# Two chained transformer blocks on one core: 238 products of the identity by itself are taken out of TensorE's waits

## The chip, the cores and the metric

The kernel runs on one core of one Trainium2 chip. The metric is device time in microseconds (us) of that core. Five engines work side by side, each on its own instruction stream: TensorE (PE, with its weight loads PEld), VectorE (DVE), ScalarE (ACT), GpSimd (POOL) and SyncE (SP), which issues the weight loads from memory. They meet only at semaphores.

## The reference

Two blocks follow each other on 256 tokens of width 1024 (with 256 context tokens beside them in the first block). Cut to what matters:

```python
def reference(x, c, ctx, c_ctx, ...):
    x = first_block(...)     # adaLN terms; even mixer: spatial gating + differential attention;
                             # odd mixer: latent attention; each  h + gate * (mix @ w_out); final rms_norm
    return second_block(x, ...)

def second_block(x, ...):
    for layer in range(2):
        # layer 0: gated linear attention + a delta-rule recurrence; layer 1: sparse attention (top 64 keys)
        x = layer_norm(DN_ALPHA * x + mix)
        x = layer_norm(DN_ALPHA * x + peer_ffn(x))   # 128*128 experts, 8 heads, top 16 each
    return x
```

None of the products that the change concerns enters any of these values.

## The kernel before

All activations are kept feature-major in SBUF as 8 chunks of 128 features (KC = 8). Every projection goes through `project`: weights arrive in a ring of four slots of 1 MB (`feed` issues them in a fixed order, `plan`, each into the slot that came free), and each slot is used in four parts (`Split`). ACT rounds a part to `w_hi` (L366), POOL or DVE takes the remainder `w_lo` (L375), and TensorE multiplies three ways (`w_hi` by `xn_hi`, `w_hi` by `xn_lo`, `w_lo` by `xn_hi`; L465). `Ahead` has the four parts of the first slot of the next projection rounded in the block before it.

The program is a row of `nc.Block()` stages; every engine waits at the end of a stage until all have ended it. Ahead of most projections stands a norm: TensorE sums the squares (L783, L913, L1786), DVE and ACT take the root and scale the 8 chunks, ACT rounds them, DVE takes the remainder, and TensorE starts part p of the first weights once chunks 2p and 2p+1 are ready (`wait_chunk`).

`hum(pe, bank, n)` (L267 to L270) puts n products of the identity matrix by itself (bf16, 512 columns) on TensorE, into a PSUM bank that holds nothing at that time. Its callers, in order of the program:

- `modulation`, the first stage (L614): TensorE sums eight weight slots with `modulate` (L580) and turns the sums in pairs with `turn_sums` (L587); DVE adds the bias (`turn_two`, L606) and goes on scaling. Behind the sums j = 5, 6 and 7 stand 4 products each.
- `project` with a norm (L437): between the norm's sums and the first part. 8 in the even projection of layer 0, 48 in the odd projection of layer 1, 24 in each of the three projections behind a `LayerNorm` (queries of the first expert layer, sparse attention, queries of the second expert layer).
- `alone` (L871): 54, in the stage of the final norm of the first block, ahead of the recurrent projection.
- `to_feature_major` with `project_next` (L1017): 10 behind the transposes (L1013), twice: ahead of the output projection of the even mixer and of that of the recurrent mixer.
- `chunk_matrices` (L2131): 8 at the end of the stage, ahead of the inversion (`invert`, L2197).
- `recurrent_finish` (L2414): 16, behind a wait for DVE's reciprocal (`sums.centred`); DVE's last instruction of this stage is L2446. The stage behind it is the `to_feature_major` above.

Of the kernel before, what the change touches and what calls it, by code (L numbers as in the profile page):

```python
# [28 lines left out]
BF16 = mybir.dt.bfloat16  # L29
# [5 lines left out]
P = 128  # L35
# [138 lines left out]
def spread(ap, axis, n):  # L174

    a = ap.unsqueeze(axis)
    shape = list(a.shape)
    shape[axis] = n
    return a.broadcast_to(shape)


class Core:
# [81 lines left out]
        act.wait_ge(self.radicand, self.answered)  # L264
        act.activation(x, x, ACT.Sqrt).then_inc(self.rooted, 1)  # L265

    def hum(self, pe, bank, n):  # L267
        x = self.ident[:, :].bitcast(BF16)
        for _ in range(n):
            pe.matmul(bank[:, :].rearrange("p (a b) -> p a b", a=2), x[:, 0:P], spread(x, 1, 2), start=True, stop=True)  # L270

    def begin(self):
        self.taken_before = self.taken

# [133 lines left out]
def project(k, x, tokens, widths, outs, store, owner, low_on="pool", norm=None, loads=(), beside=None, between=None):  # L408
# [8 lines left out]
    n = len(widths)  # L417
    loaded = k.sem(f"loaded{k.taken}") if loads else None
    with nc.Block() as block:
        k.begin()  # L420
        split = Split(k, widths, between=between)
        counts, seen = [], dict(k.ndrained)
        for b in range(n):
            for i in range(len(outs(b))):
                seen[owner(b, i)] += 1
            counts.append(dict(seen))
        k.ndrained.update(seen)
        if between:
            between.counts = counts
        if beside:  # L430
            beside.begin(counts, loaded, 16 * len(loads))

        @block.tensor
        def _(pe):
            if norm:
                norm.tensor(pe)
                k.hum(pe, k.bank[0], norm.hum)  # L437
            for b in range(n):
                if b >= 2:

                    for name in ("act", "dve"):
                        pe.wait_ge(k.drained[name], counts[b - 2][name])
                if between:
                    between.tensor(pe, b)
                if beside:
                    beside.tensor(pe, b)
                for part in range(PARTS):
                    w = split.parts(pe, PARTS * b + part)
                    if norm and b == 0:
                        norm.wait_chunk(pe, KC // PARTS * (part + 1) - 1)  # L450
                    for i, (kind, arg) in enumerate(outs(b)):
                        bank = k.bank[4 * (b % 2) + i]
                        groups = [(0, widths[b])] if kind == "token" else arg
                        for j, (f0, f1) in enumerate(groups):
                            for c in range(KC // PARTS):
                                cc = KC // PARTS * part + c
                                for q, (wp, xp) in enumerate(((0, 0), (0, 1), (1, 0))):
                                    if kind == "token":
                                        out, lhs, rhs = bank[:, 0:f1], x[xp][:, cc, arg * P:arg * P + P], w[wp][:, c, :]
                                    else:  # L460
                                        out, lhs, rhs = bank[0:f1 - f0, j * tokens:(j + 1) * tokens], w[wp][:, c, f0:f1], x[xp][:, cc, 0:tokens]

                                    mm = pe.matmul(out, lhs, rhs, start=(j == 0 and cc == 0 and q == 0),  # L465
                                                   stop=(cc == KC - 1 and q == 2), skip_group_check=True)
                    split.done(mm)
            if between:
                between.finish(pe)
            if beside:  # L470
                beside.tensor(pe, n)

        def program(name, eng):

            act, low = name == "act", name == low_on
            if norm and act:
                norm.squares(eng)
            for b in range(-1, n):
                for h in range(PARTS * (b + 1), PARTS * (b + 2)):
                    if h < PARTS * n and act:  # L480
                        split.high(eng, h)
                    if h < PARTS * n and low:
                        split.low(eng, h)
                if norm and b == -1 and name != "pool":
                    (norm.scalar if act else norm.vector)(eng)
                if b >= 0 and name != "pool":
                    for i in range(len(outs(b))):
                        if owner(b, i) == name:
                            split.wait_done(eng, PARTS * b + PARTS - 1)
                            store(name, eng, b, i, k.bank[4 * (b % 2) + i]).then_inc(k.drained[name], 1)  # L490
                if between and b >= 0 and name == "dve":
                    between.vector(eng, b)
                if beside and b >= 0:
                    {"act": beside.scalar, "dve": beside.vector, "pool": beside.gpsimd}[name](eng, b)

        @block.scalar
        def _(act):
            program("act", act)

        @block.vector  # L500
        def _(dve):
            program("dve", dve)

        @block.gpsimd
        def _(pool):
            program("pool", pool)

        @block.sync
        def _(sync):
            for dst, src in loads:  # L510
                sync.dma_start(dst, src).then_inc(loaded, 16)
            k.feed(sync, n + (len(between.own) if between else 0))
            if loads:
                sync.wait_ge(loaded, 16 * len(loads))
# [53 lines left out]
FRONT = 8  # L568
# [45 lines left out]
def modulation(k, rms):  # L614
# [5 lines left out]
    with nc.Block() as block:  # L620
# [4 lines left out]
        ahead = Ahead(k)  # L625
# [16 lines left out]
        @block.tensor  # L642
        def _(pe):
            pe.wait_ge(ready, 2)

            def turn(q):
                pe.wait_ge(k.mod_kept, q + 1)
                turn_sums(k, pe, k.bank[5 + q % 2], rows, 2)

            for j, slot in enumerate(slots):  # L650
                modulate(k, pe, slot, 30 - 2 * (j % 2), k.bank[(0, 1, 3, 4)[j // 2]][:, 0:WB], j % 2 == 0, j % 2 == 1)
                if j == 3:
                    for c in range(4):
                        pe.wait_ge(k.dve.sem, folded[c])
                        rms.sum(pe, c, 4)
                if j % 2 and j > 1:
                    turn(j // 2 - 1)
                if j > FRONT // 2:
                    k.hum(pe, k.bank[2], 4)
            turn(3)  # L660

        @block.vector
# [103 lines left out]
class RmsNorm:  # L766
# [3 lines left out]
    def __init__(self, k, layer, tokens, rstd, early, out=None, work=None):  # L770
        self.k, self.layer, self.tokens, self.out, self.work, self.early = k, layer, tokens, out, work, early
        self.squared, self.summed, self.scaled, self.rounded, self.ready = (
            k.sem(f"{s}_{layer}") for s in ("squared", "summed", "scaled", "rounded", "normed"))
        self.rstd = rstd[:, 0:tokens]
        self.hum = {0: 8, 1: 48, None: 54}[layer]

    def square(self, act, c):
        act.activation(self.work[:, c, 0:self.tokens], self.k.h[:, c, 0:self.tokens], ACT.Square).then_inc(self.squared, 1)
# [83 lines left out]
def alone(k, norm):  # L862

    with k.nc.Block() as block:
        k.begin()
        ahead = Ahead(k)

        @block.tensor
        def _(pe):
            norm.tensor(pe)  # L870
            k.hum(pe, k.bank[0], norm.hum)  # L871

        @block.gpsimd
        def _(pool):
            ahead.low(pool)

        @block.scalar
        def _(act):
            norm.squares(act)
            ahead.high(act)  # L880
            norm.scalar(act)

        @block.vector
        def _(dve):
            norm.vector(dve)

        @block.sync
        def _(sync):
            k.feed(sync, 0)
# [100 lines left out]
def to_feature_major(k, jobs, name, project_next=False):  # L990
# [6 lines left out]
    with nc.Block() as block:  # L997
        k.begin()
        ahead = Ahead(k) if project_next else None
# [7 lines left out]
        @block.tensor  # L1007
        def _(pe):
            for n, (sources, _) in enumerate(jobs):
                fills.wait_free(pe, n)  # L1010
                for j, s in enumerate(sources):
                    w = s.shape[1]
                    mm = pe.transpose(fills.bank(n)[0:w, j * P:j * P + P], s, k.ident[:, :])  # L1013
                fills.fill(mm)
            if ahead:
                fills.wait_free(pe, len(jobs))
                k.hum(pe, fills.bank(len(jobs)), 10)  # L1017

        @block.scalar
        def _(act):  # L1020
# [746 lines left out]
class LayerNorm:  # L1767


    def __init__(self, k, g, b, name, work, totalled):  # L1770
# [4 lines left out]
            k.ln_sems = [k.sem(s) for s in ("ln_summed", "ln_centred", "ln_squared", "ln_scaled", "ln_rounded", "ln_ready")]  # L1775
        self.summed, self.centred, self.squared, self.scaled, self.rounded, self.ready = k.ln_sems
        self.before, self.chunks = k.norms, KC * k.norms
        self.hum = 24
        k.norms += 1

    def tensor(self, pe):
# [299 lines left out]
def chunk_matrices(k, b, mask):  # L2081
# [13 lines left out]
    with nc.Block() as block:  # L2095
# [23 lines left out]
        def _(pe):  # L2119
            for n, ((dst, left, right, _, heads), m, g) in enumerate(jobs):  # L2120
# [6 lines left out]
                        mm = pe.matmul(fills.bank(n)[w * c:w * c + w, j * w:j * w + w], b[left][r, j, t], b[right][r, j, t],  # L2127
                                       start=True, stop=True)
                fills.fill(mm)
            fills.wait_free(pe, len(jobs))  # L2130
            k.hum(pe, fills.bank(len(jobs)), 8)  # L2131

        @block.vector
        def _(dve):
# [268 lines left out]
def recurrent_finish(k, b, sums, mix):  # L2403
# [4 lines left out]
    with nc.Block() as block:  # L2408
        k.begin()

        @block.tensor
        def _(pe):
            pe.wait_ge(sums.centred, 3)
            k.hum(pe, k.bank[0], 16)  # L2414

        @block.scalar
        def _(act):
# [1218 lines left out]
```

## Time and profile before

| | us |
|---|---|
| median of 3 runs | 2538.09 |
| lowest and highest of them | 2537.19, 2538.4 |
| the profiled execution, its own time | 2540.84 |
| its span, first to last instruction | 2539.1 |
| TensorE (PE) busy in it | 2404.1 (95%) |
| DVE, ACT, POOL busy | 1640.1 (65%), 1310.7 (52%), 597.5 (24%) |

The span and the rows are of the one profiled execution; the runs were timed without a profile. Two thirds of the span, from about 800 to 1580 and from about 1745 to 2525, are the two expert layers. PEclk is the clock that TensorE was granted, in shares of its full 2.4 GHz; 0.5 is 1.2 GHz. The mean over the span was 0.984.

### The profile page before, as it was taken

The page shows a single profiled execution, that of the slowest core. Times are in us where ns is not written, and L with a number is a line of the kernel's source. Part 1 is how long each engine was busy: PE and PEld are TensorE (multiplying, and loading weights), DVE is VectorE, ACT ScalarE, POOL GpSimd, SP SyncE. Part 2 cuts the span into 40 slices and gives each one's busy share as a digit, 9 for nine tenths or more (in the row PEclk, how much of TensorE's full clock was granted, in tenths as well). Part 3 has the DMA queues.
Part 4 walks back from the last instruction along what each step waited for, and adds up shares of the span by engine and source line. Part 5 has one row for each costly group of instructions (what it writes and reads, how often), then busy time and mean ns, then how long its engine had stood idle before and what let it go on. Part 6 is the DMA issues. An engine that isn't in the chain of part 4 may idle for free. (4 is left out here: it accounts for less than half of the span.)

```text
span 2539.1 us, 61096 instructions
## 1 busy us (share of the span) xinstructions
PE 2404.1 (95%) x22840; PEld 2268.0 (89%) x22840; DVE 1640.1 (65%) x3412; ACT 1310.7 (52%) x2403; POOL 597.5 (24%) x484
## 2 busy tenths in 40 slices
PE   5999788999989999999999999879999999999998
PEld 3998567578978999999999999768999999999997
DVE  3032643535445967778888666665967778888666
ACT  3322643456346665555445554556666555445554
POOL 0335134158336930000000000636920000000000
PEclk8999999999999999999999999989999999999999
DMA  8554023043123555444444554324555444444552
GB/s 277 160 173 150 17 63 108 28 129 123 44 67 129 190 188 181 164 163 159 166 164 164 189 190 157 126 76 134 188 192 168 164 165 166 166 165 165 185 194 84
DMA packets 153875, 373.31 MB, mean 147 GB/s; under 512 B 8920, under 2 KB 102888, under 8 KB 137232
## 3 DMA queue, kind: packets, MB, share of 16 engines
q1 hardware_dynamic: 151232, 369.27, 43.3%
q10 hardware_dynamic: 2512, 2.24, 0.3%
q8 instruction: 88, 1.44, 0.2%
q14 instruction: 43, 0.35, 0.0%
HBM read 370.44 MB, written 1.05 MB: 146 GB/s over the span
## 5 line engine op out<-in xcount | busy, mean ns | idle before, releaser
L3027 ACT ACTIVATE w_hi<-ring 128x512 fp32r<-128x512 f32 x1024 | 641.8, 632 | 674.0 <-PE bank L3082 360.4
L3033 DVE TENSOR_TENSOR w_lo<-ring,w_hi 128x512 fp32r<-128x512 f32 x864 | 589.2, 690 | 330.5 <-ACT w_hi L3027 323.6
L3082 PE MATMUL bank<-hidden_hi,w_hi 128*128 128x256 f32 x2048 | 574.9, 281 | 1.4 <-ACT hidden_hi L3165 1.4
L3064 PE MATMUL bank<-x_hi,w_hi 128*128 128x256 f32 x2048 | 575.4, 281 | 0.2
L3082 PE MATMUL bank<-hidden_hi,w_lo 128*128 128x256 f32 x2048 | 573.1, 280 | 0.0
L3064 PE MATMUL bank<-x_hi,w_lo 128*128 128x256 f32 x2048 | 572.3, 279 | 0.0
L3064 PE MATMUL bank<-x_lo,w_hi 128*128 128x256 f32 x2048 | 571.0, 279 | 0.0
L3082 PE MATMUL bank<-hidden_lo,w_hi 128*128 128x256 f32 x2048 | 570.2, 278 | 0.0
L375 POOL TENSOR_TENSOR w_lo<-ring,w_hi 128x512 fp32r<-128x512 f32 (+3 forms) x260 | 338.6, 1321 | 663.5 <-ACT w_hi L366 655.0
L3082 PEld LDWEIGHTS bank<-hidden_hi,w_hi 128*128 128x128 f32 x2048 | 385.1, 188 | 1.6 <-issue 1.6
L3064 PEld LDWEIGHTS bank<-x_hi,w_hi 128*128 128x128 f32 x2048 | 385.0, 188 | 0.8 <-ACT w_hi L3027 0.6
L3082 PEld LDWEIGHTS bank<-hidden_lo,w_hi 128*128 128x128 f32 x2048 | 385.1, 188 | 0.0
L3064 PEld LDWEIGHTS bank<-x_lo,w_hi 128*128 128x128 f32 x2048 | 385.1, 188 | 0.0
L3064 PEld LDWEIGHTS bank<-x_hi,w_lo 128*128 128x128 f32 x2048 | 384.8, 188 | 0.0
L3082 PEld LDWEIGHTS bank<-hidden_hi,w_lo 128*128 128x128 f32 x2048 | 384.8, 188 | 0.0
L366 ACT ACTIVATE w_hi<-ring 128x512 fp32r<-128x512 f32 (+2 forms) x264 | 157.2, 614 | 285.2 <-PE bank L465 273.6
L3429 POOL MEMSET small<- 128x128 f32 x2 | 0.4, 207 | 949.6 <-DVE hidden L3324 949.6
L3033 POOL TENSOR_TENSOR w_lo<-ring,w_hi 128x512 fp32r<-128x512 f32 x160 | 203.3, 1301 | 33.5 <-ACT w_hi L3027 30.5
L465 PE MATMUL bank<-w_hi,xn_hi 128*128 128x256 f32 (+1 forms) x496 | 141.9, 286 | 4.5 <-DVE xn_lo L856 4.0
L465 PE MATMUL bank<-w_lo,xn_hi 128*128 128x256 f32 (+1 forms) x496 | 139.7, 282 | 0.0
L465 PE MATMUL bank<-w_hi,xn_lo 128*128 128x256 f32 (+1 forms) x496 | 139.4, 281 | 0.0
L3317 DVE TENSOR_TENSOR small<-small 128x1536 bf16<-128x1536 bf16 x128 | 121.8, 952 | 0.0
(518 smaller groups left out, 3966.5 us busy)
## 6 DMA issues: line engine op xcount, KB each, us to landing
ring<-in_peer_uT SPq DMA_DIRECT2D x128, 1024.0 KB, 4.9
ring<-in_peer_v SPq DMA_DIRECT2D x128, 1024.0 KB, 4.8
ring<-in_even_w_in SPq DMA_DIRECT2D x26, 1024.0 KB, 5.4
ring<-in_ada_w SPq DMA_DIRECT2D x24, 1024.0 KB, 7.8
ring<-in_odd_w_in SPq DMA_DIRECT2D x12, 1024.0 KB, 5.3
ring<-in_even_w_out SPq DMA_DIRECT2D x8, 1024.0 KB, 5.7
ring<-in_odd_w_out SPq DMA_DIRECT2D x8, 1024.0 KB, 5.2
ring<-in_peer_w_q SPq DMA_DIRECT2D x8, 1024.0 KB, 5.1
```

The source lines that it names most:

```text
L366: act.activation(k.hi[g % PARTS][:, 0:n], src, ACT.Copy).then_inc(k.hi_ready, 1)
L375: eng.tensor_tensor(k.lo[g % PARTS][:, 0:n], src, k.hi[g % PARTS][:, 0:n].bitcast(F32), ALU.subtract).then_inc(k.lo_ready, 1)
L465: mm = pe.matmul(out, lhs, rhs, start=(j == 0 and cc == 0 and q == 0), stop=(cc == KC - 1 and q == 2), skip_group_check=True)
L3027: act.activation(k.hi[q][:, :], k.ring[slot][:, q * PART:q * PART + PART], ACT.Copy).then_inc(k.hi_ready, 1)
L3033: eng.tensor_tensor(k.lo[q][:, :], k.ring[slot][:, q * PART:q * PART + PART], k.hi[q][:, :].bitcast(F32), ALU.subtract).then_inc(k.lo_read ...
L3064: mm = pe.matmul(k.bank[s][:, j * T:j * T + T], a[q][:, w], b[:, cc, :], start=(cc == 0 and n == 0), stop=(cc == KC - 1 and n == 2))
L3082: mm = pe.matmul(out, a[q][:, w], b[:, j, :], start=first and cc % 2 == 0 and n == 0, stop=last and cc % 2 == 1 and n == 2, skip_group_che ...
L3317: dve.tensor_tensor(right, spread(hot, 2, 3), spread(self.gateT[:, at, :, :], 3, HALF_J // 2), ALU.mult).then_inc(self.ready, 1)
L3429: pool.memset(self.k.ones, 1.0).then_inc(self.ones_ready, 1)
```

## The change

`hum` and its seven calls go, and with them the counts that the norms held. Nothing else is edited.

```diff
-    def hum(self, pe, bank, n):
-        x = self.ident[:, :].bitcast(BF16)
-        for _ in range(n):
-            pe.matmul(bank[:, :].rearrange("p (a b) -> p a b", a=2), x[:, 0:P], spread(x, 1, 2), start=True, stop=True)
...
@@ project
             if norm:
                 norm.tensor(pe)
-                k.hum(pe, k.bank[0], norm.hum)
@@ modulation
                     turn(j // 2 - 1)
-                if j > FRONT // 2:
-                    k.hum(pe, k.bank[2], 4)
             turn(3)
@@ RmsNorm
-        self.hum = {0: 8, 1: 48, None: 54}[layer]
@@ alone
             norm.tensor(pe)
-            k.hum(pe, k.bank[0], norm.hum)
@@ to_feature_major
                 fills.fill(mm)
-            if ahead:
-                fills.wait_free(pe, len(jobs))
-                k.hum(pe, fills.bank(len(jobs)), 10)
@@ LayerNorm
-        self.hum = 24
@@ chunk_matrices
                 fills.fill(mm)
-            fills.wait_free(pe, len(jobs))
-            k.hum(pe, fills.bank(len(jobs)), 8)
@@ recurrent_finish
             pe.wait_ge(sums.centred, 3)
-            k.hum(pe, k.bank[0], 16)
```

## Rows read from the trace of the kernel before

**Rows 1.** The page: busy shares, and the granted clock in 40 slices of the span.

```profile
PE 2404.1 (95%) x22840; PEld 2268.0 (89%) x22840; DVE 1640.1 (65%) x3412; ACT 1310.7 (52%) x2403; POOL 597.5 (24%) x484
...
PEclk8999999999999999999999999989999999999999
```

**Rows 2.** Windows: stretch, its us, busy us (instructions) by engine, PEclk, DMA share, GB/s.

```profile
36.00:42.80 6.80, 5.34 (x26) 2.16 (x27) 5.14 (x12) 6.10 (x12) 0.00 (x0) 0.50 0.59 190
...
49.70:56.40 6.70, 4.16 (x12) 2.15 (x13) 4.90 (x8) 4.58 (x9) 0.00 (x0) 0.50 0.48 151
...
295.40:302.20 6.80, 2.64 (x13) 2.67 (x14) 2.83 (x6) 3.62 (x8) 1.90 (x2) 0.50 0.01 2
...
541.50:579.20 37.70, 37.36 (x288) 34.23 (x288) 16.55 (x21) 25.42 (x50) 23.39 (x20) 1.00 0.58 174
```

**Rows 3.** The same view of three later stretches.

```profile
722.10:728.90 6.80, 3.44 (x9) 1.24 (x10) 5.35 (x8) 4.59 (x11) 0.16 (x1) 0.50 0.00 0
...
737.30:760.30 23.00, 23.00 (x193) 23.00 (x194) 9.19 (x9) 7.61 (x12) 17.23 (x12) 1.00 0.51 161
...
1722.20:1725.50 3.30, 3.20 (x15) 3.12 (x15) 2.35 (x7) 3.17 (x9) 0.12 (x1) 0.50 0.00 0
```

**Rows 4.** Timeline of the first stage: start, length, engine, line, [idle before it <- releaser].

```profile
37.46 1.01 PE L587 MATMUL bank<-modsel,mod_rows 128*128 128x4 f32 x4 [4.63 <-DVE mod_rows L671]
...
38.34 1.87 PE L270 MATMUL bank<-ident 128*128 128x512 bf16 x4
...
40.13 1.94 PE L580 MATMUL bank<-ring,cond_parts 128*32 128x256 f32 x16
...
42.00 1.43 PE L270 MATMUL bank<-ident 128*128 128x512 bf16 x4
...
44.36 0.61 PE L587 MATMUL bank<-modsel,mod_rows 128*128 128x4 f32 x4
...
45.01 0.23 DVE L606 TENSOR_TENSOR mod<-bank,cols 128x4 f32<-128x4 f32 x2 [3.33 <-PE bank L587]
...
52.24 3.57 PE L270 MATMUL bank<-ident 128*128 128x512 bf16 x8 [3.40 <-PEq L620]
...
55.25 0.77 PE L465 MATMUL bank<-w_hi,xn_hi 128*128 128x256 f32 x1
```

**Rows 5.** Timeline of the end of the recurrent output stage.

```profile
725.46 5.32 PE L270 MATMUL bank<-ident 128*128 128x512 bf16 x16 [6.66 <-DVE small L2439]
...
727.95 1.23 DVE L2446 TENSOR_TENSOR mix<-mix,matrices 128x1024 f32<-128x1024 f32 x1
...
731.07 1.61 PE L1013 MATMUL bank<-ident,mix 128*128 128x128 f32 x13 [0.30 <-PEq L2408]
```

**Rows 6.** Timeline of PE, turning stage and output projection of the even mixer.

```profile
299.56 4.99 PE L1013 MATMUL bank<-ident,mix 128*128 128x128 f32 x32 [5.16 <-PEq L1216]
...
304.38 2.32 PE L270 MATMUL bank<-ident 128*128 128x512 bf16 x10
307.95 0.47 PE L465 MATMUL bank<-mixT_hi,w_hi 128*128 128x512 f32 x1 [1.25 <-PEq L997]
```

**Rows 7.** Timeline of PE at the end of the stage ahead of the inversion.

```profile
658.12 1.90 PE L270 MATMUL bank<-ident 128*128 128x512 bf16 x8
```

**Rows 8.** Timeline of PE, queries of the second expert layer.

```profile
1720.67 0.35 PE L465 MATMUL bank<-x_hi,w_hi 128*128 128x256 f32 x1 [2.28 <-DVE x_lo L1832]
...
1722.76 0.41 PE L465 MATMUL bank<-x_lo,w_hi 128*128 128x256 f32 x1
...
1724.90 0.41 PE L465 MATMUL bank<-x_hi,w_lo 128*128 128x256 f32 x1
```

**Rows 9.** Timeline of PE, queries of the first expert layer, first product of two parts.

```profile
774.60 0.36 PE L465 MATMUL bank<-x_hi,w_hi 128*128 128x256 f32 x1 [1.78 <-DVE x_lo L1832]
...
776.34 0.35 PE L465 MATMUL bank<-x_hi,w_hi 128*128 128x256 f32 x1
```

**Rows 10.** Timeline of PE, second part of the odd projection.

```profile
372.80 0.36 PE L465 MATMUL bank<-w_hi,xn_hi 128*128 128x256 f32 x1 [1.34 <-DVE xn_lo L856]
```

**Rows 11.** Timeline of PE, second part of the sparse projection.

```profile
1591.20 0.31 PE L465 MATMUL bank<-x_hi,w_hi 128*72 128x256 f32 x1 [0.84 <-DVE x_lo L1832]
```

## The prediction, written before the result was known

> **What bounds the kernel now.** I read the page first: TensorE is busy in 95% of the span, the next engine, DVE, in 65% [rows 1]. So where TensorE works without a gap, whatever lengthens its products lengthens the span, and whatever stands in its queue ahead of useful work delays it. The row of the granted clock shows where the clock is less than full: slices of less than 9 tenths stand at the start and at one slice about 1650 to 1710 us, and the mean over the span was 0.984. The windows then show what one such place looks like: 1.2 GHz in the whole of 36.0 to 42.8, 49.7 to 56.4 and 295.4 to 302.2 [rows 2], and in 722.1 to 728.9 and 1722.2 to 1725.5 [rows 3]. Each of these comes with a wait: TensorE had been idle for 4.63, 3.40, 5.16, 6.66 and 2.28 us near it [rows 4 to 6, 8]. The reader is to see that the two long expert layers are not among them, and that the question is decided in some ten places of a few microseconds. The timelines of those places come last; they tell who was waiting for the identity products, and whether the work behind them could have gone faster.
>
> Two prices are needed everywhere. At 1.2 GHz a product of a projection follows the one before it after 0.214 us (10 steps from 1722.76 to 1724.90) [rows 8]; at 2.4 GHz after 0.119 us (23.00 us for 193) [rows 3]. A stretch of dense products at half clock thus loses 1 - 0.119/0.214 = 0.44 of its length. How long does half clock last once TensorE works again? From 37.46 to 42.8, 5.3 us; from 52.24 to 56.4, 4.2 us; from 299.56 to 302.2, 2.6 us; from 725.46 to 728.9, 3.4 us [rows 2 to 6]. I take the mean, 3.9 us, and keep 2.6 and 5.3 as the ends. A dense start at half clock then loses 1.7 us (1.1 to 2.3).
>
> **The change, place by place: what is gained.** In three places useful work stands behind the products.
>
> (a) The first stage. DVE waits 3.33 us for a turning of sums, until 45.01 [rows 4]. Ahead of that turning TensorE runs 4 products at 38.34 and 4 more at 42.00. Without them: turning at 37.46, 0.88 us on (to 38.34) the seventh sum, at half clock 1.87 us (40.13 to 42.00), then the eighth, 1.87 us, then the turning at 42.08, which takes 1.01 us at half clock. DVE goes on at 43.1 instead of 45.01, 1.9 us earlier. The last turning, now at half clock too, takes 1.01 instead of 0.61 us [rows 4]: 1.5 us are left (1.0 to 1.9).
>
> (b) The even projection. Its first part needs chunks 0 and 1 and the weights rounded ahead, and both were finished in the stage before (the code orders them there), so the 8 products from 52.24 to 55.25 [rows 4] only stand in the way: 3.0 us. Before, the projection also ran from 55.25 to 56.4 at half clock, 1.15 x 0.44 = 0.5 us lost. After, it starts at half clock for 3.9 us and loses 1.7. Gain 3.0 + 0.5 - 1.7 = 1.8 us (1.2 to 2.4).
>
> (c) The recurrent output. DVE's last instruction ends at 727.95 + 1.23 = 729.2, but the 16 products, half of them at half clock, run to 730.8, and the next stage begins 0.30 us later, at 731.07 [rows 5]. It could begin near 729.5: 1.5 us (1.4 to 1.6). Of the other nine sets I count nothing as in the way; the 8 ahead of the inversion are the closest to it (at most 0.3, the gap at such a stage's end).
>
> Gains: 1.5 + 1.8 + 1.5 = 4.8 us.
>
> **What is lost.** Everywhere else TensorE now starts after an idle stretch.
>
> (d) Recurrent projection: idle where 54 products ran, then dense, 37.36 of 37.70 us busy [rows 2]. 1.7 us (1.1 to 2.3).
>
> (e) Recurrent output projection: dense, 23.00 of 23.00 us [rows 3]. The transposes ahead of it no longer raise the clock for good, as TensorE waits again between them and 737.3. 1.7 us (1.1 to 2.3). The transposes themselves, slower at half clock, are hidden by the four roundings that ACT has to do ahead of its copies; uncovered they would cost up to 1.4 us (32 of them took 4.99 us, half of it at 1.2 GHz, 13 took 1.61 us [rows 5, 6]).
>
> (f) Even output projection: idle from about 304.5 to 307.95, 3.4 us [rows 6]. Nearest rows: after 2.28 us of waiting the clock fell at 1722.2 for 3.3 us [rows 3, 8], after 1.78 us it did not [rows 9]. I take a fall with chance 0.8 and the price of that row, 3.3 x 0.44 = 1.45: 1.2 us (0 to 2.3).
>
> (g) Inversion: about 2 us idle [rows 7], between those two rows: an even chance, 0.7 us (0 to 2.3).
>
> (h) Queries of the first expert layer: a part of 12 products begins every 1.74 us (774.60 to 776.34) [rows 9], so some slack. In 3.9 us half clock does 3.9/0.214 = 18 products; full clock does two parts in 3.48 us and 3.5 products more, 27.5: 9.5 x 0.119 = 1.1 us (0.8 to 1.7).
>
> (i) Queries of the second one: the trace shows this loss already. The clock was half from 1722.2 to 1725.5 in spite of 24 identity products [rows 3, 8]. Paid 1.0, to be paid 1.1: 0.1 us (-0.2 to 0.7).
>
> (j) Odd projection: TensorE waits 1.34 us for DVE between parts of 12 products [rows 10]; half clock makes a part 12 x (0.214 - 0.119) = 1.1 us longer, which that wait hides. Nothing, as three such parts outlast 5.3 us (0 to 0.5). (k) Sparse projection: parts of 6, 0.84 us of waiting [rows 11] against 0.6 us. Nothing if the clock rises during them; if it rises only in the dense work behind them, 1.7. I take 0.3.
>
> Losses: 1.7 + 1.7 + 1.2 + 0.7 + 1.1 + 0.1 + 0.3 = 6.8 us. Net 6.8 - 4.8 = +2.0 us. The profiled span of 2539.1 becomes 2541.1 and that execution's own 2540.84 becomes 2542.8. It ran 2.75 us above the median of the timed runs, so the median, 2538.09, becomes 2540.1. That is 0.08%; about 0.2%, 5.1 us, is what can be told from no change.
>
> The Trainium skill (TensorE: Matmul & The Clock Gate, the section "HAM oscillation") speaks against this change: idle between bursts lets the clock fall, and it books "cold-penalty (extra wall vs warm)" as throttled time times (1 - 1.2/2.4), half of it. The rows show 0.44, and they show waits that would hide it, which that sum does not look at. By the page's rule every slow stretch is charged in full, the odd and the sparse projection too: about 2.0 us at each of (d), (e), (h), (j), (k) instead of my 4.8 in all. That is the third rival below.
>
> **The rivals.** First, slower: half clock lasts longer at each restart, as the longest stretch in which TensorE worked through it, 6.8 us [rows 2]. For it speaks that the windows show such a stretch with 5.34 us busy; against it, that the other three rises came sooner. Then (d), (e) cost 3.0 each, (f) 2.4, (g) 1.5, (h) 2.4, (i) 1.4, (k) 1.0, together 14.7, and (b) gains 0.5 instead of 1.8, so gains are 3.5: +11.2, or 2549.3 us. Each microsecond beyond 3.9 costs about 3 us over all places, so from 4.9 us on it decides.
>
> Second, faster: the late starts are swallowed by waits that follow. After 579.2 TensorE waits again (its dense stretch ends there [rows 2]); the stages behind (h) and (i) may do the same. If (d), (h), (i) vanish there and the clock does not fall at (f) and (g), only (e) is left: 1.7 - 4.8 = -3.1, or 2535.0 us. Against it: the other engines' work there follows TensorE's own consumption of weight parts, so it would move with it. The extreme of it, a clock that never falls, leaves all gains and returns the 1.0 us of (i): 2532.3.
>
> Third, slower: nothing is hidden, and (h), (j), (k) lose 1.7 each as dense work does, (i) 0.3. Losses 5 x 1.7 + 1.2 + 0.7 + 0.3 = 10.7, net +5.9, or 2544.0 us. Against it stand the waits of 1.34 and 0.84 us inside these starts [rows 10, 11].
>
> **How the numbers follow.** Forecast 0.67; longer half clock 0.12; losses swallowed 0.15 (of it 0.04 for a clock that hardly falls); nothing hidden 0.06. Slower by over 0.2% (above 2543.2) needs the first or the third rival: 0.17 with a part of the latter left out. Faster (below 2533.0) needs the extreme of the second: 0.04. The remaining 0.79 is no difference. The range goes down to 2535.0, the second rival, and up to 2544.5, past the third; it leaves out most of the first and the extreme of the second.
>
> **What would show it.** In the profile after: DVE's wait before the third L606 shrinks from 3.33 to about 1.4 us; the first L465 follows its stage's start at once; the first transposes behind the recurrent output follow the end of L2446 after some 0.3 us instead of 1.9. PEclk reads 0.5 for 2.6 to 5.3 us after the first products at (d), (e), (h), and parts there start later by the sums above, while the parts of (j) and (k) keep their pitch. The expert layers keep their length. I am wrong if half clock persists into the second slot of a projection, if L465 of the even projection still starts late (then something else held it), or if the expert layers change.

## The result, and the profile after

| | us |
|---|---|
| before, median of 7 runs (2537.19 to 2540.5) | 2538.4 |
| after, median of 7 runs (2541.91 to 2547.64) | 2546.0 |
| ratio, 95% interval | 1.0025 [1.0016, 1.0034] |
| after, profiled execution: own time, span | 2543.88, 2542.1 |

By the ratio the change costs 6.3 us (4.1 to 8.6), three times the forecast's 2.0. The median lies above the range that was given, whose upper end is +6.4 us; so the interval reaches into the range and does not hold the forecast.

The page of the kernel after, busy shares and granted clock in 40 slices, against [rows 1]:

```profile
PE 2366.9 (93%) x22602; PEld 2261.8 (89%) x22602; DVE 1638.3 (64%) x3412; ACT 1309.7 (52%) x2403; POOL 596.2 (23%) x484
...
PEclk8999889989989999999999999889999999999999
```

TensorE is busy 37 us less, and the clock is below full in seven slices instead of two. The windows of after, in stretches that read half clock, against [rows 2, 3]:

```profile
44.10:54.20 10.10, 6.16 (x28) 6.10 (x29) 6.38 (x13) 6.83 (x13) 0.00 (x0) 0.50 0.64 215
242.10:245.40 3.30, 3.30 (x18) 3.30 (x17) 1.38 (x2) 1.19 (x3) 0.00 (x0) 0.50 0.02 5
252.30:259.10 6.80, 6.03 (x16) 2.44 (x16) 5.02 (x13) 4.04 (x12) 0.43 (x1) 0.50 0.00 0
...
532.20:545.80 13.60, 3.63 (x17) 3.67 (x18) 7.67 (x17) 6.44 (x18) 0.96 (x2) 0.50 0.09 19
...
740.40:743.70 3.30, 3.30 (x18) 3.30 (x17) 0.00 (x0) 0.84 (x2) 1.29 (x1) 0.50 0.87 300
778.00:784.70 6.70, 6.12 (x29) 6.15 (x30) 4.23 (x11) 5.71 (x13) 1.28 (x1) 0.50 0.21 87
1590.40:1600.50 10.10, 7.79 (x34) 6.77 (x35) 5.41 (x14) 8.16 (x19) 3.50 (x3) 0.50 0.08 28
```

What the reader is to see: the time at half clock is not the price. From 532.2 to 545.8 TensorE worked for 3.63 of 13.60 us, and by the table below 1.7 us were lost; from 778.0 to 784.7 it worked for 6.12 of 6.70 us, and 2.1 us were lost. And 242.1 to 259.1 lies in two stages that the diff does not touch.

The first stage after, timeline (line 581 was 587, 600 was 606, 459 was 465), against [rows 4]:

```profile
36.45 0.61 PE L581 MATMUL bank<-modsel,mod_rows 128*128 128x4 f32 x4 [4.63 <-DVE mod_rows L663]
...
41.14 0.23 DVE L600 TENSOR_TENSOR mod<-bank,cols 128x4 f32<-128x4 f32 x2 [0.52 <-PE bank L581]
...
45.42 0.23 DVE L600 TENSOR_TENSOR mod<-bank,cols 128x4 f32<-128x4 f32 x2 [0.51 <-PE bank L581]
...
49.06 0.55 PE L459 MATMUL bank<-w_hi,xn_hi 128*128 128x256 f32 x1 [3.68 <-PEq L614]
```

DVE's wait of 3.33 us is 0.52, less than the forecast's 1.4: the turning at 36.45 took 0.61 us, at full clock (half clock began at 37.2 here), where before's took 1.01 at half, so a part of this gain is the execution's. The even projection starts as its stage does, at 49.06 instead of 55.25. The end of the recurrent output, against [rows 5]:

```profile
731.27 1.23 DVE L2429 TENSOR_TENSOR mix<-mix,matrices 128x1024 f32<-128x1024 f32 x1
732.82 1.51 PE L1003 MATMUL bank<-ident,mix 128*128 128x128 f32 x6 [10.71 <-PEq L2392]
```

The transposes follow DVE's end (731.27 + 1.23) by 0.3 us, not 1.9. All three gains are where they were forecast.

TensorE does the same other 22602 products in both kernels, in the same order. So each product's start in one profile can be set against its start in the other, and the lead or lag read off stage by stage. From before to after, in us (negative is earlier):

| place | lag grows from, to | change | forecast |
|---|---|---|---|
| first stage (a) | -1.3, -3.2 | -1.9 | -1.5 |
| even projection's start (b) | -3.2, -4.6 | -1.4 | -1.8 |
| waits near 243 and 253 | -4.6, -1.2 | +3.4 | 0 |
| even output projection and its transposes (f) | -1.3, 0.3 | +1.6 | +1.2 |
| odd projection (j) | 0.3, 0.3 | 0.0 | 0 |
| recurrent projection (d) | 0.5, 2.2 | +1.7 | +1.7 |
| inversion (g) | 1.7, 3.2 | +1.5 | +0.7 |
| recurrent output's end (c) | 3.3, 1.9 | -1.5 | -1.5 |
| recurrent output projection (e) | 1.8, 3.3 | +1.5 | +1.7 |
| sums of squares behind it | 3.3, 4.0 | +0.7 | 0 |
| queries, first expert layer (h) | 4.0, 6.1 | +2.1 | +1.1 |
| sparse projection (k) | 2.8, 3.8 | +0.9 | +0.3 |
| queries, second expert layer (i) | 4.3, 4.7 | +0.4 | +0.1 |

The places add up to +9.0. The spans differ by 3.0 only, since both expert layers, which the diff leaves alone, were 3.3 and 1.7 us shorter in this profile, the first stages 1.0 to 1.3 shorter before the first edited line mattered, and smaller differences of either sign make up the rest. The first expert layer's middle (the same product at 830.0 to that at 1574.1 before) took 744.0 us in the profile of before, 740.8 in that of after, and between 741.4 and 745.1 in the others of this study: that is the execution, not the change. The timed ratio, over many executions, is the better measure of the sum, and the lag table, of one execution each, of the places.

### The profile page after: what moved, and what is told of

Its sections match the earlier page's. It is cut to its first block and busy times, and to the rows that moved or that the text cites. A ratio compares the mean times of both kernels' runs of the same rounds, so it can differ in the third digit from the quotient of the medians.

```text
span 2542.1 us, 60621 instructions
## 1 busy us (share of the span) xinstructions
PE 2366.9 (93%) x22602; PEld 2261.8 (89%) x22602; DVE 1638.3 (64%) x3412; ACT 1309.7 (52%) x2403; POOL 596.2 (23%) x484
## 5 line engine op out<-in xcount | busy, mean ns | idle before, releaser
L459 PE MATMUL bank<-x_hi,w_hi 128*128 128x256 f32 (+4 forms) x288 | 87.7, 305 | 40.7 <-DVE x_lo L1818 20.1
```

## The experiments

Lags below are read as in the table, each kernel's one profile against that of before. Before was timed again beside each group of kernels, and its medians differ a little, so ratios are given.

**The sets in the way, and the others.** e1_front takes out the sets that the forecast counted as gains, e2_cover all the others (eight sets, where the recorded texts say nine).

```diff
 e1_front
-                if j > FRONT // 2:
-                    k.hum(pe, k.bank[2], 4)
...
-        self.hum = {0: 8, 1: 48, None: 54}[layer]
+        self.hum = {0: 0, 1: 48, None: 54}[layer]
...
-            k.hum(pe, k.bank[0], 16)
 e2_cover
-        self.hum = {0: 8, 1: 48, None: 54}[layer]
+        self.hum = {0: 8, 1: 0, None: 0}[layer]
...
-        self.hum = 24
+        self.hum = 0
...
-                k.hum(pe, fills.bank(len(jobs)), 10)
...
-            k.hum(pe, fills.bank(len(jobs)), 8)
```

> The kernel before without the 12 products of the first stage, the 8 ahead of the even projection and the 16 of the recurrent output; all others stay. If these three sets stood in the way of useful work, as the forecast has it, the time is 4.7 us shorter than before (the trace after shows 1.9 + 1.4 + 1.5 us at these places): about 2533.5, a ratio of 0.998. Rival: they kept the clock up for work that comes later (the stretch from 240 to 260 us read half clock in the trace after, 3.4 us lost, and full clock in that of before), so that only 1 us or nothing is gained, and this profile shows half clock there too.

Measured: ratio 1.0003 [0.9994, 1.0012]. The gain of 4.7 us is not there: the rival held. The 1.5 us of (c) alone lie at the very end of the interval. In its profile the even projection leads by 4.0 us at 64 us, 3.3 of it at (a) and (b) as forecast, but by 0.6 at 261. The 3.4 us lost between are those of after.

> The kernel before without the other nine sets (48, 54, three times 24, twice 10, 8 ahead of the inversion and nothing else); the 12, the 8 and the 16 that e1_front takes out stay. By the forecast's own prices +6.8 us (2545.2). By the places read off the trace after: 1.5 each for the even output, the recurrent and the recurrent output projection, 1.8 inversion, 2.1 + 0.4 + 0.95 for the three starts behind a layer norm, 0 for the odd projection: +9.8 us (2548.2). Rival of e1_front: with the first 12 and 8 kept, the stretch from 240 to 260 reads full clock as in the trace before.

Measured: ratio 1.0049 [1.0036, 1.0062], +12.4 us (9.1 to 15.7). The interval holds the 9.8 of the places and not the 6.8 of the forecast's prices; the lag is 8.7 us as the second expert layer begins. Two places cost more here than in after: (e) 2.8 instead of 1.5, as half clock lasted 6.0 us from its first product, and (c), where the 16 products that stay took 6.03 us, all at half clock, instead of 5.32, and so lose 0.7. What one set is worth depends on which others stay.

**A second profile of before.** The kernel is unedited.

> The kernel before, unedited, for a second profile of the same program. If the falls of the clock in stretches that the change leaves alone (240 to 260, the sums of squares ahead of the expert layers) and the pace in the expert layers are a matter of the execution, this profile differs from the first of before by some us there: the first expert layer, 3.3 us longer in the first profile than in that of after, may come out shorter. If they belong to the program, all half-clock stretches come where they did and the layers take the same time. The ratio is 1.000 by both.

Measured: ratio 1.0000 [0.9991, 1.0009]; span 2538.4. The same program read half clock at 255.4 to 258.6, where the first profile of before read full clock, and lost 0.6 us there. Its first stages were 2.2 us shorter up to 45 us, its first expert layer's middle as long (744.1), the second's 1.7 longer. So from execution to execution a fall of the clock can come or stay away, and stages differ by 2 us; a loss of 3.4 near 250 is outside of that, as the next runs show.

**The three sets behind the layer norms.**

```diff
-        self.hum = 24
+        self.hum = 0
```

> The kernel before without the three sets of 24 behind the layer norms alone. By the forecast's prices (half clock for 3.9 us at each start, part of it hidden) +1.1 + 0.1 + 0.3 = +1.5 us. If starts that are fed part by part stay at half clock longer (the trace after: 6.2, 5.3 and 8.2 us from the first product on), 2.1 + 0.4 + 0.95 = +3.5 us, with half clock of over 5 us at each of the three. Rival: the clock falls in these waits even with 24 products, as it did once in the trace before, and nothing changes.

Measured: ratio 1.0015 [1.0006, 1.0024], +3.8 us (1.5 to 6.1). Half clock lasted 5.2, 8.0 and 5.2 us from the first product on; the lags grew by 1.7, 0.8 and 0.4 there. That agrees with the 3.5 us by the places of after, and the interval leaves the forecast's 1.5 at its very end.

**The two waits near 243 and 253.** TensorE waits there 1.9 us for DVE's last sum of `Deferred` and 3.3 us for the first exponentials of the differential attention. The first differences, PE timelines; before:

```profile
244.51 0.60 PE L587 MATMUL bank<-modsel,mod_rows 128*128 128x32 f32 x4 [1.91 <-DVE mod_rows L759]
...
250.71 1.99 PE L1228 MATMUL bank<-kT,qT 64*128 64x512 f32 x8 [1.05 <-PEq L997]
...
255.95 1.13 PE L1228 MATMUL bank<-kT,qT 64*128 64x512 f32 x4 [3.26 <-ACT prob L1272]
...
257.79 1.13 PE L1228 MATMUL bank<-kT,qT 64*128 64x512 f32 x4
```

and after (line 1215 was 1228):

```profile
239.96 0.60 PE L581 MATMUL bank<-modsel,mod_rows 128*128 128x32 f32 x4 [1.91 <-DVE mod_rows L751]
...
247.82 1.99 PE L1215 MATMUL bank<-kT,qT 64*128 64x512 f32 x8 [1.05 <-PEq L987]
...
253.07 2.08 PE L1215 MATMUL bank<-kT,qT 64*128 64x512 f32 x4 [3.26 <-ACT prob L1259]
...
256.12 2.08 PE L1215 MATMUL bank<-kT,qT 64*128 64x512 f32 x4
```

The waits for DVE and for ACT are the same 1.91 and 3.26 us; what follows the second takes 2.08 instead of 1.13. Three kernels put products into these two waits: e7_front_fill (on top of e1_front), e8_front_fill_ln28 (24 made 28 as well) and e11_after_fill (on top of after).

```diff
             pe.wait_ge(k.drained[name], self.counts[12][name])
+        k.hum(pe, k.bank[1], 7)
         pe.wait_ge(k.mod_kept, 4 + LATE)
...
+                if u == 1:
+                    k.hum(pe, k.bank[2], 13)
                 if u + 1 < n_units:
                     scores(u + 1)
 e8_front_fill_ln28, e5_front_ln28
-        self.hum = 24
+        self.hum = 28
```

> e1_front (without the 12, the 8 and the 16) with 7 products of the identity put into TensorE's wait ahead of the last turning of sums near 243 us and 13 into its wait of 3.3 us for the first exponentials near 253 us. If e1_front's gain was given back because the clock falls in these two waits once the program comes to them earlier, the stretch from 240 to 262 us now reads full clock, costs 3.4 us less than in e1_front, and the time is 3 to 5 us under before: ratio 0.998 to 0.999. Rival: the falls there are a matter of the execution and the gain is lost in the noise of other stages; then this kernel is within 0.05% of e1_front.

Measured: ratio 0.9982 [0.9972, 0.9992], 4.6 us faster than before (2.0 to 7.1), where e1_front gained nothing that shows. Its profile, PE timeline and windows:

```profile
249.01 2.98 PE L270 MATMUL bank<-ident 128*128 128x512 bf16 x13
252.34 1.13 PE L1227 MATMUL bank<-kT,qT 64*128 64x512 f32 x4 [0.35 <-ACT prob L1273]
254.17 1.13 PE L1227 MATMUL bank<-kT,qT 64*128 64x512 f32 x4
```

```profile
240.00:262.00 22.00, 18.48 (x110) 10.90 (x108) 16.85 (x37) 12.63 (x31) 4.94 (x4) 1.00 0.00 1
```

Full clock throughout, 1.13 us again.

> e7_front_fill with 28 in place of 24 products behind the layer norms, so that they end about 1 us nearer to the first product of the projection. Where the clock falls in these waits in spite of 24 (the trace before: 1.0 us at the queries of the second expert layer), it should stay full: up to 1.0 us less than e7_front_fill, with no half clock in the first parts behind the three norms. Rival: the clock falls there because the products of the projection come in parts with waits between, whatever the wait ahead holds; then it equals e7_front_fill.

Measured: ratio 0.9980 [0.9970, 0.9990]. No half clock at the three starts in its profile; e7_front_fill read it for 3.4 us at two of them. The intervals of the two kernels overlap almost wholly, so whether the four extra products help the time stays open. Both beat before and after.

> e1_front with 28 in place of 24 products behind the layer norms, without the 20 products of e7_front_fill near 243 and 253 us. A second profile of a program that comes to 240 us about 4 us earlier: if the falls there go with that, it reads half clock twice between 240 and 262 us and loses about 3.4 us there, as e1_front and the kernel after did; if they are a matter of the execution, it loses 0 to 0.7 us as the four profiles with the first 20 products do. Time between e1_front's 2539.9 and 1 us less.

Measured: ratio 1.0001 [0.9992, 1.0011]. It lost 2.8 us more in this stretch than e3_repeat, like e1_front and after.

> The kernel after with nothing but 7 products of the identity in the wait near 243 us and 13 in that near 253 us. If the forecast failed mainly because the gain ahead of the even projection is given back in these two waits, this kernel is about 3.4 us faster than after: near +3 us over before (ratio 1.001), and reads full clock from 240 to 262 us. If what failed is the prices at the later starts alone, it stays within 1 us of after (ratio 1.0025).

Measured: ratio 1.0011 [1.0002, 1.0020], +2.8 us (0.5 to 5.1) where after has +6.3. The stretch takes 16.95 us again. By the two middles, twenty products in two waits that the change did not touch return more than half of its loss; the intervals of the two ratios overlap, so the size is the profile's 3.3 us rather than the timing's.

**Why there.** Two kernels move only the time at which the program comes to these waits: products in the middle of the even projection, where TensorE has no wait.

```diff
+        if b == 4:
+            k.hum(pe, k.bank[1], 12)      # e10_late6: 6
         for i, j in enumerate(self.at.get(b, ())):
             modulate(k, pe, self.slots[j], 30 - 2 * j, self.bank(b, i), True, True)
```

> e1_front with 12 products of the identity (2.6 us) inside the even projection, at its fifth slot, where TensorE has no wait. They warm nothing, they only make the program come to 243 us as late as with the products of before. If the falls at 243 and 253 us depend on when the program arrives there, they are gone or short as in the profiles with the first 20 products (0 to 0.7 us lost from 240 to 262); if the first 20 products prevented them in some other way, the stretch loses about 3.4 us as in e1_front.

> e1_front with 6 such products (1.3 us) at the same place. By the theory of arrival the loss from 240 to 262 us is neither certain nor excluded: it changes with the delay, and may take a value that neither kernel showed. By the rival it is 3.4 us again.

Measured: 1.0003 [0.9993, 1.0013] and 1.0005 [0.9993, 1.0016]; the timing alone does not tell the two theories apart, the profiles do. In the table, "turning" is the start of the turning of sums near 243, "values" that of the first product with the values (`proj`, `pT`), both from the timelines, and "us" the time between. "Rise" is the end of the last half clock ahead of them, which lies in the even projection; from there to the turning the clock is full, and "since" is the time between.

```
kernel               rise   turning  since   values     us
before               56.48   244.51  188.0   261.42  16.91
e3_repeat            53.95   242.18  188.2   259.70  17.52
e2_cover             54.47   242.80  188.3   260.34  17.54
e4_ln                55.79   243.98  188.2   261.50  17.52
e9_late12            54.64   242.80  188.2   260.32  17.52
e10_late6            55.92   242.62  186.7   260.98  18.36
e6_dense             57.56   243.55  186.0   263.65  20.10
after                54.30   239.96  185.7   260.23  20.27
e1_front             54.98   240.52  185.5   260.80  20.28
e5_front_ln28        55.88   241.29  185.4   261.64  20.35
with products in the two waits:
e8_front_fill_ln28   53.88   239.53  185.7   256.48  16.95
e11_after_fill       55.74   241.12  185.4   258.07  16.95
e7_front_fill        55.53   240.86  185.3   257.80  16.94
```

Four kernels without the 12 and the 8 products, neither delayed nor filled (after, e1_front, e5_front_ln28 and e6_dense, which comes below) lose 3.2 to 3.4 us against before. Delayed by 2.6 us, such a kernel takes 17.52, as the kernels with those products do; delayed by half of that, a value of its own. It is not the time in the span that decides: e6_dense comes to the turning at 243.55, later than three of the kernels that lose 0.6 us at most, and loses 3.2. The time since the clock last rose sorts all ten: 188.0 to 188.3 us, 0 to 0.6 lost; 186.7, 1.5; 185.4 to 186.0, 3.2 to 3.4. With the 8 products the rise came 0.7 to 1.2 us after the first product of the even projection, without them 4.6 to 5.7 us after it, so that more of the projection was done by then and the waits followed the rise sooner. From e6_dense:

```profile
57.60:245.20 187.60, 184.84 (x1650) 174.19 (x1650) 36.42 (x86) 48.65 (x91) 84.97 (x76) 1.00 0.51 163
245.30:248.70 3.40, 3.40 (x19) 3.40 (x17) 0.95 (x2) 1.19 (x2) 0.00 (x0) 0.50 0.02 5
255.60:262.30 6.70, 5.64 (x15) 2.30 (x16) 4.92 (x13) 4.33 (x13) 0.72 (x1) 0.50 0.00 0
```

The windows show where the clock is half, in e9_late12:

```profile
242.50:255.90 13.40, 7.81 (x52) 5.49 (x52) 8.89 (x18) 6.51 (x13) 4.92 (x4) 1.00 0.00 1
256.10:259.30 3.20, 3.20 (x11) 1.36 (x11) 2.84 (x8) 1.93 (x5) 0.00 (x0) 0.50 0.00 0
```

and in e10_late6:

```profile
243.80:247.10 3.30, 3.02 (x15) 3.05 (x16) 0.69 (x1) 0.78 (x2) 0.00 (x0) 0.50 0.02 5
247.20:263.00 15.80, 10.51 (x61) 5.95 (x61) 13.19 (x26) 9.51 (x22) 4.93 (x4) 1.00 0.00 1
```

One fall behind the second wait, or one behind the first, or (after, e1_front, e5_front_ln28, e6_dense) both, or none (before). Against e1_front, e9_late12 and e10_late6 change nothing but the amount of work between the rise and the waits, and the loss changes with it. Each kernel stands here with one profile; that the loss follows the time since the rise is read off these ten.

**How long half clock lasts at a start.** e6_dense is after with one number changed, so that a projection behind a norm starts only when all eight chunks are ready.

```diff
-                        norm.wait_chunk(pe, KC // PARTS * (part + 1) - 1)
+                        norm.wait_chunk(pe, KC - 1)
```

> The kernel after, with the first part of each projection behind a norm made to wait for all eight chunks instead of two, so that all its parts can run without a pause. If half clock lasts long (6.2, 5.3 and 8.2 us) in the starts behind the layer norms because their parts come with waits between, it now lasts 3 to 4 us from the first product on, as in the other dense starts. If it is only the place of the start against the chip's own moments, it lasts as long as before, 5 to 8 us. Each such projection ends later than in after, since its first product waits some 3 to 6 us longer, so the time is 5 to 12 us above after by both.

Measured (two runs): ratio 1.0121 [1.0099, 1.0142], some 24 us above after and more than both theories gave: the waits ahead of the five starts behind a norm are 3.8 to 8.1 us longer than in after, 27 us in all. First products of after, PE timeline, at (h), (k), (i):

```profile
778.58 0.55 PE L459 MATMUL bank<-x_hi,w_hi 128*128 128x256 f32 x1 [5.99 <-DVE x_lo L1818]
...
1592.29 0.46 PE L459 MATMUL bank<-x_hi,w_hi 128*72 128x256 f32 x1 [6.23 <-DVE x_lo L1818]
...
1724.97 0.55 PE L459 MATMUL bank<-x_hi,w_hi 128*128 128x256 f32 x1 [7.46 <-DVE x_lo L1818]
```

and of e6_dense:

```profile
792.58 0.56 PE L459 MATMUL bank<-x_hi,w_hi 128*128 128x256 f32 x1 [11.69 <-DVE x_lo L1818]
...
1613.88 0.46 PE L459 MATMUL bank<-x_hi,w_hi 128*72 128x256 f32 x1 [10.97 <-DVE x_lo L1818]
...
1747.24 0.55 PE L459 MATMUL bank<-x_hi,w_hi 128*128 128x256 f32 x1 [12.20 <-DVE x_lo L1818]
```

Half clock ended at 784.8, 1600.5 and 1730.2 in after, 6.2, 8.3 and 5.3 us from these starts; at 798.3, 1617.5 and 1750.6 in e6_dense, 5.7, 3.6 and 3.3 us. That does not show that pauses lengthen it. Behind its first product TensorE ran without a pause at (h) and (i) in after too, since a part at half clock takes as long as the next part needs to come; only (k) had pauses, two of 0.21 us. And the same starts, with the same two pauses at (k) and none at the others, read half clock for 5.2, 8.0 and 5.2 us in e4_ln, but for 6.0, 5.0 and 4.6 us in e2_cover. So without any pause it lasted from 3.3 to 5.3 us at (i), and with the same two pauses from 5.0 to 8.3 us at (k). What sets it stays open; it could be the place of the start, as near 250, and that was not tried.

## Why the prediction was wrong

**The step that failed** is "Gains: 1.5 + 1.8 + 1.5 = 4.8 us". Its mechanism and its sizes hold (1.9, 1.4, 1.5), but (a) and (b) were taken as if a lead of 3.3 us went on to the end. It was asked what is late next for every wait that the products filled, and not for the waits that the program then comes to. The profile of before showed full clock at the waits near 243 and 253, so they were priced at nothing. All four kernels without the 12 and the 8 products that neither filled these waits nor were delayed ahead of them read half clock there twice and lost 3.2 to 3.4 us, about 2.8 more than e3_repeat, e2_cover and e4_ln, which lost 0.6. e1_front shows the gain gone, e7_front_fill shows it back, and e9_late12 and e10_late6 that the loss goes with the time since the rise. It is not the lead itself that gives the gain back: e6_dense came to the first wait only 1.0 us earlier than before and lost as much. With this term the forecast would have been near +4.8.

**The sizes that were off** are the starts with a part of 12 or 6 products at a time. The mean of 3.9 us for half clock fits (d), (g) and (f) in after (3.7, 3.3 and 3.6 us from the first product to its end), and (e), where it began 1.4 us after the first product and lasted 3.4; it does not fit (h), (k), (i) with 6.2, 8.3 and 5.3. As e2_cover had 6.0 at (e) and 4.6 at (i), this is no fixed property of these starts. (h) cost 2.1 instead of 1.1; (k) 0.9 instead of 0.3, by the condition that was named, that the clock does not rise during those parts; (i) 0.4 instead of 0.1. The inversion was put at an even chance of 1.45, the fall came, and it paid 1.5. The sums of squares near 767 lost 0.7 at a wait of 1.71 us that is the same in before: another fall that no edited place accounts for, seen in after and e2_cover and not in e1_front, e3_repeat or e11_after_fill.

Point by point: (a), (b), (c), (d), (e), (f), (j) right in place and within 0.4 us; (g), (h), (i), (k) right in place and too small, by 2.7 us together; the stretch near 250 missing. 2.0 + 2.8 + 2.7 = 7.5, with the sums of squares 8.2, inside the timed 4.1 to 8.6. One sign of being wrong, that the expert layers change, came true in the profile of after (3.3 and 1.7 us shorter); the unedited layers differ as much between the other profiles, so it does not speak against the mechanism.

**The rivals.** The first, longer half clock, was half right: its 6.8 us are neared or passed at (h) and (k), 6.2 and 8.3, and not at the others. The second, losses swallowed, is out: the lags built up at (d) and (h) were still there 20 us later and more (2.2 us at 577, 6.1 at 805). The third, nothing hidden, is out for the odd projection (0.0) and gave too much for (k) (1.7, measured 0.9). The Trainium skill's sum (TensorE: Matmul & The Clock Gate, "HAM oscillation") can be made from the granted clock: the traces read half clock for 83.0 us in before and for 156.5 in after, and half of the 73.5 us between gives an estimate of 37 us. The time rose by 6.3. The trace disagrees with that sum where half clock falls into waiting: TensorE stood idle for 27 of the 83.0 us and for 59 of the 156.5, as in 532.2 to 545.8, where it worked for 3.63 of 13.60, and at (j) the slower work was hidden. The three gains also stand against it.

## What to carry to other kernels

Price work that fills waits by place. Here identity products were worth 1.5 to 2 us at most starts that followed a long wait (2.8 once), were worth nothing where the start is paced by another engine, and cost up to their full length where useful work stood behind them. When an edit moves the program, look at the next waits behind it as well, even those that show full clock now: behind a wait of 2 or 3 us the clock may or may not fall, and in three kernels filling the two waits kept it full. The time since the clock last rose told the runs apart here; the time in the span did not. Set the same instruction's start in two profiles side by side: it tells a stage that was edited from one that merely ran differently.

## What was not expected of the hardware

What two short waits (1.9 and 3.3 us) cost goes by how long before them the clock had risen, some 185 to 188 us earlier: 1.3 us of delay in between moved the loss in one stretch from 3.4 to 1.5 us, 2.6 us to 0.6. And the expert layers, dense and unedited, took 740.8 to 745.1 us in one stretch at full granted clock, a spread of 0.6% from execution to execution with no single long wait in it. The cause of that was not looked for.
